# Residual loads one tile later, and four output projections behind the last values

**Trace summary.** The page is one execution under the profiler, slowest core; times in us unless marked ns, Lnnn a source line. Parts: engine busy times, 40 slices in busy tenths (PEclk is TensorE's granted clock), DMA queues, the critical chain, the costliest instruction groups (busy, mean ns, idle before and its releaser), DMA issues.

```text
span 2754.1 us, 60365 instructions; the slowest of 8 cores (2730.4 to 2754.1 us)
## 1 busy us (share of the span) xinstructions
PE 2617.9 (95%) x20400; PEld 1277.6 (46%) x20400; DVE 1438.3 (52%) x2499; ACT 1408.8 (51%) x2094; POOL 676.0 (25%) x992
## 2 busy tenths in 40 slices
PE   6789799999999999999999999999999899999977
PEld 3444344444444454445444444444444444444433
DVE  1355355565645555555555565555555555556553
ACT  3455355554555545455555545554555455555532
POOL 1012222231322222222223232222222222313222
PEclk9999899999999999999999999999999999999989
DMA  9665954554555454445454544555454545444444
GB/s 276 166 181 142 217 190 158 188 167 157 182 163 196 154 187 158 159 158 185 165 180 170 175 167 161 182 161 190 154 180 156 164 161 181 159 172 152 156 138 134
DMA packets 91349, 470.79 MB, mean 171 GB/s; under 512 B 10776, under 2 KB 10904, under 8 KB 68016
## 3 DMA queue, kind: packets, MB, share of 16 engines
q1 hardware_dynamic: 53472, 323.79, 35.0%
q0 software_dynamic: 25488, 99.10, 12.9%
q10 hardware_dynamic: 12096, 44.05, 4.9%
HBM read 424.92 MB, written 57.18 MB: 175 GB/s over the span
## 4 chain that ended last, share of the span: by engine, by line
PE 82%; DMA 9%; issue 3%; DVE 2%; POOL 1%; ACT 1%; SPq 0%; DVEq 0%; POOLq 0%; ACTq 0%
PE MM L443 34%; PE MM L435 21%; PE MM L568 10%; DMA y<-xr 5%; PE OB L518 5%; PE S L493 4%; DMA wbuf<-wu 2%; PE S L498 2%; PE MM L452 2%; PE MM L473 1%; PE MM L554 1%; DVE xr L826 1%; PE MM L464 1%; DMA hT<-w_ada 1%; ACT PT L665 1%
## 5 line engine op out<-in xcount | busy, mean ns | idle before, releaser
L443 PE MATMUL MM<-hT,wbuf 128*128 128x512 bf16 (+1 forms) x4720 | 1117.0, 381 | 19.1 <-DMA wbuf<-wu 14.3
L665 ACT ACTIVATE PT<-S 128x1024 bf16<-128x1024 f32 x650 | 664.2, 1022 | 291.1 <-PE S L498 148.8
L443 PEld LDWEIGHTS MM<-hT,wbuf 128*128 128x128 bf16 x4720 | 424.5, 98 | 490.4 <-issue 55.0
L648 ACT ACTIVATE th<-MM 128x512 f32<-128x512 f32 x480 | 286.2, 596 | 503.4 <-PE MM L443 372.9
L706 DVE TENSOR_TENSOR PT<-PT,TN 128x1024 bf16<-128x1024 bf16 x350 | 280.1, 801 | 397.0 <-ACT PT L665 394.7
L435 PE MATMUL MM<-wbuf,hT 128*128 128x512 bf16 x1952 | 462.8, 381 | 5.6 <-DMA wbuf<-wu 4.1
L933 POOL TENSOR_TENSOR mT<-m 128x512 bf16<-128x512 f32 x160 | 213.2, 1332 | 567.1 <-DVE m L807 566.0
L929 POOL TENSOR_TENSOR oab<-otmp,sz 128x256 bf16<-128x256 f32 x320 | 220.0, 708 | 442.1 <-DVE otmp L733 441.6
L706 DVE TENSOR_TENSOR PT<-PT,TS 128x1024 bf16<-128x1024 bf16 x230 | 183.7, 799 | 255.8 <-ACT PT L665 255.5
L568 PE MATMUL MM<-oT,wbuf 128*128 128x512 bf16 x1280 | 315.3, 380 | 0.0
L435 PE MATMUL MM<-wbuf,mT 128*128 128x512 bf16 x1280 | 306.0, 383 | 9.8 <-POOL mT L933 5.8
(11 more groups left out here) (81 smaller groups left out, 1941.7 us busy)
## 6 DMA issues: line engine op xcount, KB each, us to landing
wbuf<-win_bf SPq DMA_DIRECT2D x152, 1024.0 KB, 5.5
wbuf<-win_bf SPq DMA_DIRECT2D x152, 768.0 KB, 5.0
xs<-xe ACTq DMA_DIRECT2D x84, 512.0 KB, 4.7
xr<-xe POOLq DMA_DIRECT2D x80, 512.0 KB, 5.4
y<-xr POOLq DMA_DIRECT2D x80, 512.0 KB, 6.1
wbuf<-win_bf SPq DMA_DIRECT2D x19, 512.0 KB, 6.9
wbuf<-wu POOLq DMA_DIRECT2D x8, 1024.0 KB, 13.6
win_bf<-wbuf SPq DMA_DIRECT2D x8, 1024.0 KB, 10.1
```

The costliest lines, as they stand in the source:

```text
L443: m = e.matmul(bank[:, 0:ntok], lhsT=ws[:, kc, c0:c0 + 128], rhs=src[:, kc, 0:ntok], start=(kc == 0), stop=(kc == 7))
L648: e.activation(out=th[:, i % 2, :], in_=bank[:, :], func=AF.Tanh, scale=0.5).then_inc(s_th, 1)
L665: e.activation(out=PT[:, n % NPT, :], in_=S[:, :], func=AF.Exp).then_inc(s_exp, 1)
```

**Starting point.**

| what | before |
|---|---|
| time, median of 3 runs | 2764.39 us (2761.0 to 3168.2) |
| the profiled execution's own time | 2755.62 us |
| its span, slowest core (core 3) | 2754.1 us |
| TensorE busy | 2617.9 us, 95% |
| VectorE, ScalarE, GpSimd busy | 52%, 51%, 25% |
| chain that ended last: TensorE | 82% |
| chain that ended last: stores y<-xr | 5% |
| GpSimd idle until a store y<-xr ended | 212.3 us, 54 times |
| TensorE idle until VectorE's normalised heads (otmp) | 34.3 us, 25 times |
| issue to landing, median: xr<-xe and y<-xr | 5.4 us and 6.1 us |
| last block's attention ends, about | 2680 us |
| TensorE's last matmul ends | 2740.7 us |

**Reference program.**

```python
h = rms_norm(x, g_pre) * (1 + scale) + shift
qa, ka, va, za, qb, kb, vb, zb, ga, gb = split(h @ w_in)
oa = neighbourhood_attention(qa, ka, va, na_rpb) * silu(za)      # 8 heads of 64
ob = sliding_window_attention(qb, kb, vb, sink) * silu(zb)       # 8 heads, 2 key/value heads
merged = sigmoid(ga) * (oa @ w_pa) + sigmoid(gb) * (ob @ w_pb)
y = merged @ w_out
return x + gate * rms_norm(y, g_post)
```

**Change tried.** In the last block, the last four fills (the output projections of tiles 2 and 3 of the block before) are taken out of the spread between the attention steps. One stands behind each of the last two value steps, one ahead of the last `turn` and one behind it. The load of a tile's residual, which was issued in `res` two tiles ahead, ahead of that tile's store, is now issued one tile ahead, right behind the small reciprocal root. There are three buffers, so it waits for the store of the tile two back from the one at hand, where it waited for that of the tile one back.

```diff
+        kept = fills[-4:] if k == n_tb - 1 else []
+        fills = fills[:len(fills) - len(kept)]
         total = sum(weight(f) for f in fills)
...
     while lagging:
         value_step()
-    order += [w[1] for w in later]
+        order += kept[0:1]
+        kept = kept[1:]
+    order += kept[0:-1] + [w[1] for w in later] + kept[-1:]
     order += h_items(n_tb - 1) + out_items(n_tb - 1)
...
                 e.wait_ge(s_sy, i + 1)
                 e.tensor_tensor(out=c[3], in0=c[2], in1=small[:, SM_MH:SM_MH + 1], op=ALU.pow).then_inc(s_ry, 1)
+                if i >= 1:
+                    load_xr(i + 1)
             elif what == "res":
                 i = 4 * k + item[2]
                 xi = i % NXR
-                load_xr(i + 2)
                 e.wait_ge(s_xo, i + 1)
                 e.dma_start(out=y[i * 128:(i + 1) * 128, :], in_=xr[:, xi, :]).then_inc(d_y[xi], 16)
```

**Predicted.** TensorE, busy for 95% of the span, was taken to bound the kernel. Gains of 15 to 16 us at the seam, 0 to 3 us in the middle blocks and 0 to 1 us at the end, about 16 us, gave 2748 us (range 2739 to 2762).

**Outcome.** Run time stayed within half a per cent, up by 0.26%.

The changed kernel takes 2768.94 us (median of 22 runs), the kernel before 2762.49 us beside it (22 runs as well). In some executions of either kernel the cores of one half of the chip ran at a lower clock and took longer; ratios and means over executions leave these out. The ratio is 1.0026, with a 95% interval of 1.0017 to 1.0034: slower by some 7 us, clear of the noise.

The account below looks back on a forecast made before the run.

Parts of the forecast that it names:

- the last block's seam: Between the last block's attention and its gates: 17.7 us of waiting and slow matmuls, of which 15 to 16 us come off.
- in the middle blocks: TensorE waits 34.3 us for normalised heads; earlier GpSimd work removes a little, later loads return some: 0 to 3 us gained.
- at the end: After GpSimd's last wait: its 2.44 us go, but the last load lands later than VectorE's addition began; 0 to 1 us.
- The strongest other side: In most of the 80 tiles VectorE waits 1 to 2 us for loads, passed to TensorE: about 2785 us, within 2%.

Follow-up runs that it names:

- its control with three buffers: The changed kernel with the tanh tiles and scaled projection in bfloat16, still three residual buffers and loads one tile ahead; ratio to before 1.0027.

**Why the prediction was wrong.**

The main cause of the measured outcome: the residual loads, issued one tile ahead and only behind the reciprocal root, land after VectorE wants them at each block's fourth tile. VectorE's idle time ahead of that tile's addition rose from 1.37 to 3.14 us; its list is in order, so the heads' normalising came later, and TensorE's idle time for it rose from 20.3 to 33.7 us between 350 and 2570 us. With the later loads put in alone the kernel took 1.0034 of the time of before. With a fourth residual buffer and loads two tiles ahead at the same place it took 0.9900, where its control with three buffers took 1.0027. With the load moved to the first half of the projection it took 0.9954. The last block became 4.8 us shorter, a third of what was forecast for it, and could not make up for this.

Point by point:

- *Forecast: the last block's seam gives back 15 to 16 us (10.4 and 3.5 us of waiting, 3.8 us of slow matmuls, 2 us left).* The mechanism held: ahead of the last turn, where it transposes the gated heads of the last tile, TensorE now waits 1.2 to 1.6 us. The size did not. The 10.4 us were those of the slowest core alone; on the eight cores that wait was 5.9 to 10.4 us, 7.8 us in the mean. The 3.5 us just before were that core's too: the seven others waited 2.3 us there, and all eight still do. The waits for normalised heads over the whole last block did not shrink but grew, from 4.2 to 7.1 us in the mean of the cores; with the new order alone they grew just so, with the later loads alone they did not. Another wait, for the merged halves ahead of the block's first output projection, grew from 3.2 to 3.4 us to 4.1 to 4.2 us on all eight cores; it did so with the new order alone too, and not with the loads alone. That both come from the remaining fills being spread thinner over the attention steps is my reading, not shown. In the sum TensorE's idle time in the last block fell by only 2.4 us (19.1 to 16.7 us), and what it lost at the lower clock by 2.2 us (6.1 to 3.9 us). The time from the last block's first exponential to TensorE's last matmul fell from 175.3 to 170.4 us: 4.8 us, a third of the forecast. Each part alone gave 2.8 us (loads) and 2.0 us (order).
- *Forecast: in the middle blocks later loads and earlier GpSimd work come out at 0 to 3 us gained.* This is the step that failed, and it turned the sign. (The prediction gave no working for it.) The blocks up to the last one grew by 10.9 us in the mean of the cores. GpSimd's earlier work did pay, as forecast: TensorE's waits for gated heads, 3.9 us, went to nothing. The waits for normalised heads rose by 13.4 us. This term was off by 11 to 14 us, the seam by some 11 us; by these sums the time would have stayed inside the range with either of them right, so it took both misses.
- *Why it failed.* The only price that the prediction had for a load was the median of 5.4 us, set against tiles 4.4 to 6 us apart. The price depends on the moment: the loads of the second and third tiles landed in 4.6 us, that of the fourth in 7.3 us, where it ran beside the weight loads, and the fourth had the shortest lead besides (some 4.4 us without the wait). The kernel before had hidden this by asking two tiles ahead, 9.8 us ahead of the use, and its load landed in 4.9 us with 1.8 us of overlap with weight loads.
- *Forecast: nothing to 1 us at the end.* About right: GpSimd's 2.44 us wait went, but the additions of the last tiles wait 1.3 and 1.5 us for their loads instead, and from TensorE's last matmul to the end it is 13.5 us against 13.2 us.
- *The strongest other side, VectorE waiting 1 to 2 us in most tiles and 2785 us in all.* The mechanism was the one that came, the price was not: the wait stands almost only at the fourth tile, 3.1 us long, and TensorE took over 13 us of the 60 to 77 us that a core's VectorE waits. It was held to be the unlikely case.

What stays open: 2 us of the 10.9 us lost in the blocks, and 3 us of what the kernel with four buffers gains, for which idle time and clock do not account; and whether a quicker landing alone would have cured the fourth tile's wait. The kernel with four buffers shows that a longer lead alone does, beside just as many weight loads.

**What to carry to other kernels.**

Moving a load later to free the engine that issues it can move it into other traffic: price its landing at the new moment, against the lead that is left there, by what else is started there, and not by the median over the run. Where an engine works in order, a wait on it is paid by whatever stands next in its list, here the normalising that TensorE needed; and behind a stop such as the 6.31 us one TensorE also pays in its clock (1.7 us on eight matmuls), though over the blocks as a whole the clock took no more than before. And a gap read on the slowest core is to be looked up on the others before its size goes into a sum.

**What the runs showed of the hardware.**

In the changed kernel a load of 512 KB issued by GpSimd landed in 4.6 us in the mean when hardly any weight load ran beside it, and in 7.3 us when SyncE's weight loads and a store did; in one such case the DMA engines were at their full share, with 342 GB/s in a stretch of 5 us. Without weight loads the means of the other kernels go from 4.3 us (third tile, kernel before) to 5.5 us (third tile, with the load moved to the first half of the projection and 4.0 us of a store beside it). After TensorE had stood for 6.31 us its granted clock was 0.51 in the next 5 us, near its lower level of 1.2 GHz, and eight matmuls took 3.60 us instead of 1.89 us.
